# Token rows of a mixture of experts: read from a DRAM buffer sorted by block, in place of one-hot matmuls, with three weight places and 16 KB weight rows

## The chip, the cores and the metric

The kernel runs on one core of a Trainium2 chip (trn2). The metric is device time in microseconds of one execution. The profile shows one execution of its own. Its engines are PE (TensorE), DVE (VectorE), ACT (ScalarE), POOL (GpSimd) and SP (SyncE, which only issues transfers here). Sixteen DMA engines carry the transfers of all queues.

## What is computed

One layer of a diffusion backbone: three token mixers over 512 latent and 256 context tokens of width 1024, and then, for the 512 latent tokens, a mixture of 32 SwiGLU experts. The router picks one of 4 groups and 2 experts of its 8 for each token. This is the part that matters (weights are fp32: gate and up 1024x512 and down 512x1024 for each expert, 6.29 MB together, 201 MB for all):

```python
def expert_block(args):
    xblk, e = args
    a = jax.nn.silu(xblk @ w_gate[e]) * (xblk @ w_up[e])
    return a @ w_down[e]
...
y = jax.ops.segment_sum(yb * buf_w[:, None], buf_tok, num_segments=n_tok + 1)[:n_tok]
...
xl = xl + mod_l[5] * hier_moe(hl, *moe_w)
return rmsnorm(xl, g_final)
```

## The kernel before

It is written engine by engine, with semaphores by hand. Up to the experts it runs the mixers (until about 1248 us), then a second RMSNorm, the routing and the expert loop.

**Ahead of the loop.** PE transposes the normalised tokens h2T back into rows ("htok", 8 tiles of 128x512), and ACT copies them into h2tok. h2tok is then split exactly into three bf16 parts: ACT casts the high part (L1398) and the middle one (L1403), POOL subtracts (L716, L720), DVE does the last two subtractions (L1945). Meanwhile DVE works the routing out (L1902 to L1969): the experts of each token, a table of 33 block numbers (the first block of each expert, `table`), and `idx`, the place of each of the 1024 assignments in a list of blocks of 64 rows. Each expert has at least one block; there are at most 48 blocks, and 33 with these inputs.

**The expert loop.** PE, ACT and DVE each run an outer loop over 16 pairs of experts, with two bodies written out (par 0 and 1), and in each body an inner loop over the blocks of the expert, whose bounds are read from `table` (two value loads for each expert on each of the three engines). PE in one block: 16 matmuls for gate and 16 for up (L1138), half of the rows' k tiles to the upper half of the bank; 48 matmuls that gather half of the next block's token columns with a one-hot matrix and the three bf16 parts (L1116); 4 transposes of the activation (L1145), when DVE has it (a_ok); the other 48 gather matmuls; 16 matmuls with down (L1155). ACT: copies the lower half of gate out of the bank (L1421), Silu (L1423), the lower half of up (L1425), the two gathered halves (L1409), the two lower halves of y (L1431), and it issues the y write of the block to DRAM (L1433). DVE: builds the one-hot matrix for the block after next (L1976, L1983, L1984), adds gate's halves (L2002), up's (L2004), multiplies (L2007), copies the transposes (L2009), adds y's halves (L2014).

SP's queue: the weights of experts 0 and 1 are loaded ahead of the loop (L523, L528) into two sets of three places of 2 MB; those of expert e+2 each follow when the matmuls of expert e have read the place (L537). A place is laid out with 128 consecutive weight rows across the partitions, so that each row of the transfer is 2 KB (gate, up) or 4 KB (down).

**After the loop.** When the last y write has landed, ACT says so (L1436). POOL then loads mod_out and g_last and issues 8 indirect gathers of y rows, 2 for each tile of 128 tokens (L729). DVE combines them in four passes for each tile (L2029 to L2032), ACT makes the norm (L1439, L1440), DVE scales (L2022), and POOL writes the tile (L734).

**At the start.** POOL zeroes the 16 blocks of y_scr that may stay unused with 16 writes of 256 KB (L591), and waits for them before it spills x to DRAM (L601).

## Time and profile before

| | us |
|---|---|
| median of 3 runs | 1882.49 (1879.73 to 1892.58) |
| the profiled execution | 1888.39 |
| its span, first to last instruction | 1886.6 |
| mean granted TensorE clock | 0.933 of 2.4 GHz |

Busy shares of the span are: PE 85%, PE's weight loads 58%, DVE 51%, POOL 25%, ACT 23%. Durations below are of the profiled execution, and its times run from the start of its span. A busy share is a mean over stages with different limits, so a stage is read by its own windows, and a wait by the order of time around it. "Issue to landing" is the time from the instruction that issues a transfer to its completion.

### The profile page before, as it was taken

To read this page: it belongs to the slowest core of one execution; us is meant where nothing else is said; L and a number is where in the kernel's file an instruction comes from. 1 tells how busy PE (TensorE), PEld (TensorE's weight loads), DVE (VectorE), ACT (ScalarE), POOL (GpSimd) and SP (SyncE) were. 2 spreads that over 40 slices of the span, in tenths; PEclk is the share of its full clock that TensorE was granted. 3 is DMA by queue.
4 is the path that set the end of the run, shared out by engine and by line. 5 is a ranking of instruction groups with operands and counts; after the bars stand their busy time and mean duration, and the time that the engine had idled before them with its cause. 6 is when DMAs were issued, how large, how long until landed. Compare 5 with 4: busy or idle time off the path is not lost.

```text
span 1886.6 us, 25618 instructions
## 1 busy us (share of the span) xinstructions
PE 1603.2 (85%) x10029; PEld 1099.1 (58%) x10030; DVE 963.2 (51%) x1498; ACT 433.2 (23%) x822; POOL 468.5 (25%) x309
## 2 busy tenths in 40 slices
PE   5899998969999997756699898894998989899890
PEld 4888644648787883444587576674444444444440
DVE  2479702573436674449749899435332333333335
ACT  2122203422002123520200100023223232322321
POOL 4213101143653312435644353603000000000002
PEclk9899999989999998869899999897999999999995
DMA  8502212001222115420136235265999999999974
GB/s 298 179 6 85 90 45 78 12 1 45 89 90 80 57 45 125 119 69 0 45 92 188 89 112 167 93 223 134 376 396 397 396 397 396 395 396 352 397 283 161
DMA packets 156785, 330.00 MB, mean 175 GB/s; under 512 B 4124, under 2 KB 29068, under 8 KB 156464
## 3 DMA queue, kind: packets, MB, share of 16 engines
q1 hardware_dynamic: 122112, 280.12, 40.3%
q0 software_dynamic: 7008, 27.76, 5.2%
q10 hardware_dynamic: 27600, 21.24, 3.7%
q8 instruction: 43, 0.70, 0.2%
q14 instruction: 22, 0.18, 0.0%
HBM read 311.98 MB, written 17.13 MB: 174 GB/s over the span
## 4 chain that ended last, share of the span: by engine, by line
PE 58%; DVE 19%; ACT 7%; DMA 6%; issue 5%; ACTq 2%; POOL 2%; SPq 0%; DVEq 0%; POOLq 0%
PE bank L818 25%; PE bank L1155 6%; PE bank L1138 6%; PE bank L862 4%; DMA arena<-a_scr 4%; DVE arena L1830 3%; PE bank L1116 3%; PE bank L894 3%; PE bank L881 2%; POOL arena L662 2%; DVE w_high L1459 1%; PE bank L802 1%; DVE arena L2004 1%; DVE arena L2007 1%; PE bank L1145 1%
## 5 line engine op out<-in xcount | busy, mean ns | idle before, releaser
L551 POOL TENSOR_TENSOR ring_low<-arena,w_high 128x1024 fp32r<-128x1024 f32 x104 | 262.4, 2527 | 364.7 <-DVE w_high L1459 364.7
L1138 PE MATMUL bank<-arena 128*64 128x512 f32 x1056 | 232.2, 592 | 1.1 <-ACT arena L1409 1.1
L818 PE MATMUL bank<-hT_low,w_high 128*128 128x512 f32 x576 | 227.0, 394 | 0.0
L1459 DVE CAST w_high<-arena 128x1024 fp32r<-128x1024 f32 x104 | 96.9, 938 | 134.8 <-PE bank L818 97.2
L1138 PEld LDWEIGHTS bank<-arena 128*64 128x64 f32 x1056 | 75.5, 137 | 151.6 <-issue 150.4
L818 PE MATMUL bank<-h_high,w_high 128*128 128x512 f32 x384 | 151.9, 396 | 1.4 <-DVE hT_low L1505 0.9
L818 PE MATMUL bank<-h_high,ring_low 128*128 128x512 f32 x384 | 150.3, 391 | 0.0
L1557 DVE SCALAR_TENSOR_TENSOR arena<-arena,vec 128x512 f32<-128x512 f32 (+1 forms) x156 | 133.5, 856 | 5.5
L725 POOL DMA_DIRECT2D arena<-mod_scr x1 | 0.6, 563 | 543.2 <-ACT ms L1436 543.2
L1116 PEld LDWEIGHTS bank<-arena 128*128 128x128 bf16 x3264 | 111.3, 102 | 39.9 <-issue 39.4
L1116 PE MATMUL bank<-arena 128*128 128x64 bf16 x3264 | 116.3, 199 | 12.4 <-DVE arena L1983 12.4
L1155 PE MATMUL bank<-arena 128*64 128x512 f32 x528 | 124.2, 613 | 0.0
L818 PEld LDWEIGHTS bank<-hT_low,w_high 128*128 128x128 f32 x576 | 110.3, 191 | 22.4 <-issue 0.2
L2014 DVE TENSOR_TENSOR arena<-bank,arena 64x512 f32<-64x512 f32 x66 | 42.2, 677 | 125.2 <-ACT arena L1431 125.2
L894 PE MATMUL bank<-arena 128*128 128x257 f32 x288 | 68.3, 399 | 23.8 <-DVE arena L1637 19.2
L1218 ACT ACTIVATE arena<-bank 128x512 f32<-128x512 f32 (+1 forms) x52 | 35.7, 691 | 212.3 <-PE bank L818 212.3
L862 PE MATMUL bank<-arena 128*128 128x512 f32 x192 | 82.8, 593 | 0.0
L818 PEld LDWEIGHTS bank<-h_high,w_high 128*128 128x128 f32 x384 | 72.7, 189 | 16.2 <-issue 1.8
L818 PEld LDWEIGHTS bank<-h_high,ring_low 128*128 128x128 f32 x384 | 72.6, 189 | 15.6
L894 PEld LDWEIGHTS bank<-arena 128*128 128x128 f32 x288 | 57.4, 201 | 35.9 <-DVE arena L1637 20.4
L1830 DVE SCALAR_TENSOR_TENSOR arena<-arena,csil 128x128 f32<-128x128 f32 x168 | 75.1, 447 | 6.0
L818 PE MATMUL bank<-br_high,w_high 128*128 128x512 f32 x192 | 77.4, 403 | 0.0
(393 smaller groups left out, 2791.4 us busy)
## 6 DMA issues: line engine op xcount, KB each, us to landing
arena<-in_w_exp_gate_dram SPq DMA_DIRECT2D x32, 2048.0 KB, 14.8
arena<-in_w_exp_up_dram SPq DMA_DIRECT2D x32, 2048.0 KB, 17.7
arena<-in_w_exp_down_dram SPq DMA_DIRECT2D x32, 2048.0 KB, 14.4
arena<-in_w_in_dram SPq DMA_DIRECT2D x22, 2048.0 KB, 7.7
arena<-in_w_ada_dram SPq DMA_DIRECT2D x6, 2048.0 KB, 8.6
arena<-in_w_branch_dram SPq DMA_DIRECT2D x6, 2048.0 KB, 8.4
arena<-in_w_ada_dram ACTq DMA_DIRECT2D x24, 512.0 KB, 5.3
y_scr<-arena ACTq DMA_DIRECT2D x33, 256.0 KB, 5.8
```

Of the source, the lines that this page charges most:

```text
L551: g.tensor_tensor(raw_tile(u, ring_low), raw_tile(u), w_high[u % NHI].bitcast(f32), ALU.subtract).then_inc(w_lo, 1)
L662: g.tensor_tensor(decay[i % 2][:, d], decay[i % 2][:, d], mask[:, None, :].to_broadcast([P, SH, P]), ALU.subtract).then_inc(dmask, 1)
L818: ins = mm(bk(gi)[:, 0:n_tok], a[:, k, :], b, start=k + j == 0, stop=(k, j) == (KT - 1, 2))
L862: ins = mm(bk(gi)[:, :], tok, ring[n % NW][:, k, :], start=k == 0, stop=k == KT - 1)
L894: ins = mm(bank[(4, 6, 7)[n % 3]][:, 0:HD + 1], attn[u % 2][:, cc, P * i:P * i + P], vone[:, cc, (HD + 1) * h:(HD + 1) * (h + 1)], start=j ...
L1116: ins = mm(bank[(0, 5)[half]][:, BS * (m % 4):BS * (m % 4) + BS], part[:, i, P * m:P * m + P], onehot[:, i, :], start=i + j == 0, stop=(i, ...
L1138: ins = mm(bank[1 + j][at:at + BS, :], xg[:, k, :], w[:, k, :], start=k < 2, stop=k >= KT - 2)
L1155: ins = mm(bank[3 + half][BS * odd:BS * odd + BS, :], aT[:, f + odd, :], w[:, f + odd, 512 * half:512 * half + 512], start=f == 0, stop=f ...
L1459: v.tensor_copy(w_high[u % NHI], raw_tile(u)).then_inc(w_hi, 1)
L1557: ins = v.scalar_tensor_tensor(a, src[:, j:j + w], tap(j), a, ALU.mult, ALU.add)
L1830: ins = v.scalar_tensor_tensor(o, w[:, k, :], csil[:, k, 0:1], o, ALU.mult, ALU.add)
L2014: v.tensor_tensor(y_sb[0:BS, 512 * half:512 * half + 512], bank[3 + half][0:BS, :], y_low[0:BS, 512 * half:512 * half + 512], ALU.add).the ...
```

## The change

- The three bf16 parts, the one-hot matrices and the gather matmuls go. ACT copies htok into h2tok with the columns in another order (by_row); POOL then scatters the rows of h2tok into a DRAM buffer `blk_scr` in the order of the blocks: 8 indirect DMAs of 128 rows, once.
- For each block, ACT issues two loads of 64 half rows (2 KB each) from `blk_scr` two blocks ahead (load_rows). PE transposes them with 4 transposes, ACT copies the columns out of the bank (take_columns). The result of the block is written over its rows in `blk_scr`.
- Weights have three sets of places (NGRP = 3). Expert 2's gate is loaded after stat2, its up after htok, its down after the scatters. The layout of a place changes from `(k p) n` to `(p k) n`: each partition reads 16 KB in one piece, and the columns of x and of the activation are ordered to match.
- ACT and DVE run one loop over all blocks and read the table once. PE keeps a loop per expert.
- ACT's Silu is written twice, to both halves of the partitions; DVE's product reads both halves of up from the bank in one pass of 128x512. The 4 transposes of the activation become 4 matmuls with `fold`, which also add the halves. DVE multiplies y by mod_out in the block (one more pass of 64x1024), and mod_out is loaded ahead of the loop; the final combination has two passes in place of four.
- The zero fill covers all 49 blocks (12.8 MB) in one transfer, issued after h_back (about 226 us), and only the scatter waits for it. The 16 writes at the start and their wait go.

```diff
-            for j in range(NE, MAXB):
-                pool.dma_start(y_scr[j], zero_src[0:BS, :]).then_inc(y_zero, 16)
...
-            pool.wait_ge(y_zero, 16 * (MAXB - NE))
-
...
             pool.wait_ge(h_back, 1)
+            pool.dma_start(blk_scr.rearrange("b s d -> s b d"), zero_src[0:BS, None, :].to_broadcast([BS, MAXB + 1, D])
+                           ).then_inc(y_zero, 16)
...
+            def load_expert(e, j, s):
+
+                src, kk = ((w_exp_gate[0][e], KT), (w_exp_up[0][e], KT), (w_exp_down[0][e], DE // P))[j]
+                sp.dma_start(slot9[s].rearrange("p (k n) -> p k n", k=kk), src.rearrange("(p k) n -> p k n", p=P)
+                             ).then_inc(expert_in[s], 16)
...
+            sp.wait_ge(stat2, 1)
+            load_expert(2, 0, first_slot[2])
+            sp.wait_ge(gemm_done, place[("htok", 7)] + 1)
+            load_expert(2, 1, first_slot[2] + 1)
+            sp.wait_ge(sorted_out, 16 * 2 * NC_LAT)
+            load_expert(2, 2, first_slot[2] + 2)
...
+            def reload_expert(e, par):
+
+                before = sp.value_load(table[0:1, bass.ds(e - (NGRP - 1), 1)], min_val=1, max_val=MAXB)
+                for j, done in enumerate((gate_mm, up_mm, y_mm)):
+                    sp.wait_ge(done, before)
+                    load_expert(e, j, first_slot[par] + j)
...
+            pool.wait_ge(y_zero, 16)
+            pool.wait_ge(idx_ok, 1)
+            rows_scr = blk_scr.rearrange("b s d -> (b s) d")
+            for i in range(NC_LAT):
+                pool.wait_ge(act_read, read_no[place[("htok", 2 * i + 1)]][1])
+                for j in range(2):
+                    g.indirect_dma_start(out=rows_scr, in_=h2tok[:, i, :], in_offset=None,
+                                         out_offset=bass.IndirectOffsetOnAxis(ap=idx[:, 2 * i + j:2 * i + j + 1], axis=0),
+                                         bounds_check=MAXB * BS - 1).then_inc(sorted_out, 16)
...
+                    pe.wait_ge(x_blk_in, blk * 32 + 64)
+                    last_of(rows_to_columns(), x_tr)
+                    pe.wait_ge(a_ok, blk + 1)
+                    for f in range(DE // P):
+                        ins = mm(bank[6][:, BS * f:BS * f + BS], act_tok[:, P * f:P * f + P], fold, start=True, stop=True)
+                    last_of(ins, a_tr)
...
+            with act.Fori(0, n_blocks, 1) as blk:
+                act.wait_ge(gate_mm, blk + 1)
+                A(gate_sum[0:BS, :], bank[1][BS:2 * BS, :], ACT.Copy).then_inc(gate_lo, 1)
+                act.wait_ge(gate_ok, blk + 1)
+                for odd in range(2):
+                    A(gate_act[BS * odd:BS * odd + BS, :], gate_sum[0:BS, :], ACT.Silu).then_inc(sg_ok, 1)
+                take_columns(blk + 1)
+                load_rows(blk + 2)
+                act.wait_ge(y_mm, blk + 1)
+                act.wait_ge(y_out, blk * 16 + 16)
+                for half in range(2):
+                    A(y_low[0:BS, 512 * half:512 * half + 512], bank[3 + half][BS:2 * BS, :], ACT.Copy).then_inc(y_lo, 1)
+                act.wait_ge(y_sum, blk + 1)
+                act.dma_start(blk_scr[blk], y_sb[0:BS, :]).then_inc(y_out, 16)
...
+            with dve.Fori(0, n_blocks, 1) as blk:
+                dve.wait_ge(gate_lo, blk + 1)
+                v.tensor_tensor(gate_sum[0:BS, :], bank[1][0:BS, :], gate_sum[0:BS, :], ALU.add).then_inc(gate_ok, 1)
+                dve.wait_ge(up_mm, blk + 1)
+                dve.wait_ge(sg_ok, blk * 2 + 2)
+                v.tensor_tensor(act_tok.rearrange("s (f p) -> s p f", p=P), bank[2][:, :].rearrange("s (p f) -> s p f", p=P),
+                                gate_act.rearrange("s (p f) -> s p f", p=P), ALU.mult).then_inc(a_ok, 1)
```

## Rows read from the trace of the kernel before

**Rows 1.** The page, part 2: GB/s moved in 40 slices of 47.2 us.
```profile
GB/s 298 179 6 85 90 45 78 12 1 45 89 90 80 57 45 125 119 69 0 45 92 188 89 112 167 93 223 134 376 396 397 396 397 396 395 396 352 397 283 161
```

**Rows 2.** Windows of the expert loop and of three blocks in it.
```profile
core 0: us, PE busy (x) PEld busy (x) DVE busy (x) ACT busy (x) POOL busy (x), PEclk, DMA share, GB/s
1316.30:1842.00 525.70, 474.48 (x4884) 231.19 (x4884) 165.09 (x328) 159.32 (x261) 0.00 (x0) 0.97 0.99 375
1541.67:1558.35 16.68, 14.01 (x150) 6.74 (x148) 5.04 (x10) 6.12 (x9) 0.00 (x0) 1.00 1.04 396
1558.35:1572.99 14.64, 14.02 (x151) 6.74 (x149) 5.04 (x10) 3.67 (x7) 0.00 (x0) 1.00 1.04 397
1716.35:1734.41 18.06, 15.60 (x151) 7.60 (x148) 5.04 (x10) 6.12 (x9) 0.00 (x0) 0.91 1.03 381
```

**Rows 3.** The gate weights' loads by tile, issued 1320 to 1700 us.
```profile
DMA to landing us min/median/max: 10.2/16.3/19.3
```

**Rows 4.** Order of time in one block: start, duration, engine, line [idle before].
```profile
1544.03 0.50 ACTq L1433 DMA_DIRECT2D y_scr<-arena  x1
1547.08 1.28 ACT L1421 ACT_TABLE_LOAD   x1 [4.03 <-issue]
1548.37 0.59 ACT L1421 ACTIVATE arena<-bank 64x512 f32<-64x512 f32 x1
...
1548.98 1.28 ACT L1423 ACT_TABLE_LOAD   x1
...
1550.28 0.63 ACT L1423 ACTIVATE arena<-arena 64x512 f32<-64x512 f32 x1
...
1552.88 0.66 PE L1145 MATMUL bank<-ident,arena 128*128 128x128 f32 x4 [2.67 <-DVE arena L2007]
...
1553.57 0.42 DVE L2009 COPY arena<-bank 128x256 f32<-128x256 f32 x1 [0.75 <-PE bank L1145]
1554.87 3.65 PE L1155 MATMUL bank<-arena 128*64 128x512 f32 x16
```

**Rows 5.** Groups by line in the loop: busy us, mean ns | idle before.
```profile
L1421 ACT ACT_TABLE_LOAD x16 | 20.5, 1283 | 61.7 <-issue 61.7
```

**Rows 6.** Order of time in the routing.
```profile
1283.88 3.44 POOL L716 TENSOR_TENSOR arena<-arena 128x512 f32<-128x512 f32 x3 [7.92 <-ACT arena L1398]
...
1285.12 1.11 DVE L1914 TENSOR_TENSOR arena<-arena 128x32 f32<-128x32 f32 x1
...
1308.01 0.17 DVE L1969 CAST idx<-arena 128x8 uint32<-128x8 f32 x1
```

**Rows 7.** The tile y_scr: its gathers (ns min/median/max), and landings of its transfers.
```profile
L729 POOL DMA_INDIRECT arena<-y_scr,idx x8: 1007/1019/1106, 1849.6 to 1859.0; - x8
...
DMA to landing us min/median/max: 2.9/5.9/18.6
```

**Rows 8.** The issues of transfers: KB each, median us from issue to landing.
```profile
y_scr<-arena ACTq DMA_DIRECT2D x33, 256.0 KB, 5.8
...
y_scr<-arena POOLq DMA_DIRECT2D x16, 256.0 KB, 11.5
...
arena<-y_scr,idx POOLq DMA_INDIRECT x8, 5.8
```

**Rows 9.** Order of time after the loop: two of a tile's four passes.
```profile
1862.38 1.28 DVE L2030 SCALAR_TENSOR_TENSOR arena<-arena 128x1024 f32<-128x1024 f32 x1
...
1863.70 1.22 DVE L2031 TENSOR_TENSOR arena<-arena 128x1024 f32<-128x1024 f32 x1
```

**Rows 10.** Order of time between two blocks of one expert, on ACT.
```profile
1704.08 0.50 ACTq L1433 DMA_DIRECT2D y_scr<-arena  x1
1705.37 0.59 ACT L1421 ACTIVATE arena<-bank 64x512 f32<-64x512 f32 x1 [2.27 <-PE bank L1138]
```

**Rows 11.** Windows in which rows of 16, 2 and 4 KB move, columns as above.
```profile
40.00:44.00 4.00, 2.81 (x23) 2.41 (x22) 2.22 (x1) 1.05 (x2) 0.00 (x0) 1.00 1.05 435
1254.00:1266.00 12.00, 12.00 (x69) 8.56 (x67) 6.02 (x4) 0.69 (x1) 0.00 (x0) 1.00 1.05 387
1294.00:1298.00 4.00, 1.22 (x4) 0.93 (x4) 2.89 (x8) 3.67 (x7) 3.04 (x3) 0.50 1.04 421
```

More of the change, by code:

```diff
@@ L353, in build @@
         b_route = area(38492, 36)
[L355 to L357 removed]
         xltok = area(44904, NC_LAT, D)
[L359 to L360 removed]
+        mod_out = area(43000, D)
+        g_last = area(32768, D)
         TMP = 42600
@@ L541, in _ @@
+            with sp.Fori(1, NE // NGRP, 1) as ep:
+                for par in range(NGRP):
+                    reload_expert(NGRP * ep + par, par)
+            for e in range(NE // NGRP * NGRP, NE):
+                reload_expert(e, e % NGRP)
         @block.gpsimd
@@ L1160, in _ @@
+            with pe.Fori(0, NE // NGRP, 1) as ep:
+                for par in range(NGRP):
+                    expert(NGRP * ep + par, par, ep)
+            for e in range(NE // NGRP * NGRP, NE):
+                expert(e, e % NGRP, e // NGRP)
         @block.scalar
@@ L1388, in _ @@
                     A(gsc, gsc, ACT.Exp).then_inc(gexp_ok, 1)
-                if q == Q_EXP + 1:
                     act.wait_ge(topexp_pre, 1)
                     A(etmp, etmp, ACT.Exp).then_inc(topexp_ok, 1)
-                if q < 8:
-                    i, half = q // 2, q % 2
-                    at = slice(512 * half, 512 * half + 512)
-                    src = got("htok", q)
-                    A(h2tok[:, i, at], src[:, :], ACT.Copy).then_inc(act_read, 1)
-                    act.wait_ge(act_read, read_no[place[("htok", q)]][1])
-                    A(parts[0][:, i, at], h2tok[:, i, at], ACT.Copy).then_inc(split_hi, 1)
@@ L1399, in _ @@
-                if q >= 2:
-                    i, half = (q - 2) // 2, q % 2
-                    at = slice(512 * half, 512 * half + 512)
-                    act.wait_ge(split_lo, q - 1)
-                    A(parts[1][:, i, at], h2tok[:, i, at], ACT.Copy).then_inc(split_mid, 1)
-            act.wait_ge(table_ok, 1)
-            def take_gathered(n, half):
-                act.wait_ge(gather_mm, n * 2 + (half + 1))
-                A(xg[:, 4 * half:4 * half + 4, :].rearrange("p k s -> p (k s)"), bank[(0, 5)[half]][:, 0:4 * BS],
-                  ACT.Copy).then_inc(xg_ok, 1)
@@ L1434, in _, with load_rows @@
-            n_blocks = act.value_load(table[0:1, NE:NE + 1], min_val=NE, max_val=MAXB)
+                i, half = q // 2, q % 2
+                src = got("htok", q)
+                A(by_row(h2tok, i, half).rearrange("p b f -> p f b"), src[:, :].rearrange("p (f b) -> p f b", b=KT),
+                  ACT.Copy).then_inc(act_read, 1)
+            def load_rows(n):
+                for half in range(2):
+                    act.dma_start(x_tok[BS * half:BS * half + BS, :], blk_scr[n][:, 512 * half:512 * half + 512]
+                                  ).then_inc(x_blk_in, 16)
```

257 lines of the change are left out of this document (86 added, 171 removed).

## The prediction

> **What bounds the kernel now.** I read the page first: the last quarter of the 40 slices moves 396 GB/s in nearly every slice [rows 1], and that quarter is the expert loop, which the windows view puts at 1316.3 to 1842.0 us, 525.7 us for 33 blocks of 64 rows [rows 2]. A full transfer queue suggests a transfer bound, so I looked next for who waits. The weights do not: from issue to landing a gate load takes 10.2 to 19.3 us [rows 3], while its place was freed by the gate matmuls of the expert two before, some 28 us ahead of its use (two blocks less 3.4), so PE never stands for weights. The order of time of one block shows the real chain. The gate and up matmuls end 6.9 us in; PE then needs the activation, and in the block at 1541.67 it gets it only at 1552.88, after a stand of 2.67 us [rows 4]. What is late there is ACT: it issues the y write, reads two table values, and then pays two table loads of 1.28 us, one ahead of the gate copy and one ahead of Silu [rows 4]. There are 16 such pairs in the loop, one for each even expert [rows 5]. A block without them takes 14.64 us, one with them 16.68 us, and 18.06 us where the stand is followed by a stretch at the lower clock level (mean granted clock 0.91) [rows 2]. With 18 blocks at 14.64 (block 0 has its loads behind it before its gate matmuls end), the other 15 average (525.7 - 263.5)/15 = 17.5 us: 0.8 above the clean 16.68, which is what the clock takes. So the loop is bound by PE plus ACT's lateness, with the transfers about 5% behind it: one expert is 6.29 MB of weights and 0.26 MB of y, 6.55/396 = 16.5 us, against a mean block of 15.9.
>
> **Before the loop.** Three things change. (a) The splitting of h2tok into three bf16 parts goes. POOL's subtractions take 1.15 us each and slow small DVE operations beside them: L1914 on 32 elements takes 1.11 us there [rows 6]. There are nine such slow ones, 0.7 to 1 us too long each, and DVE's own two subtractions (L1945) go too, as long as POOL's. I take 9.5 us off idx, 1308.2 [rows 6] to 1298.7 (bounds 6 and 10). ACT's copies into the permuted h2tok are on strided rows, but the last is needed only by the last scatter. (b) Eight scatters follow idx on POOL's queue. The eight gathers at the end are their nearest row: starts from 1849.6 to 1859.0, 1.3 us apart [rows 7], so the last is issued at 1308 and, at the 5.8 us of a gather [rows 8], lands at 1314. But expert 1's weights and now expert 2's gate and up are also queued (10.5 MB from 1274.6), so some 4 MB of these share the engines with the scatters' 4.2 MB: I take 1320 (bounds 1314 and 1324). Everything waits for them: SP's load of down(2), ACT's row loads, PE. (c) Two row loads, four transposes and one ACT copy: 1 us of issue, 3 to 6 us to land (a lone y write of twice the size lands in 2.9 [rows 7], one among weights in 5.8 [rows 8]), 1.4 us for the rest: 8 us. The loop starts at 1328 (1322 to 1333) in place of 1316.3: 11.7 us later.
>
> **Zero fill.** The 16 writes at the start (4.2 MB, 11.5 us each to land [rows 8]) compete with x and ctx; 12.8 MB are now written behind h_back, where the page's slices 5 to 8 move little and POOL's next transfer is wanted some 75 us later. I take a gain of 1.5 us (0 to 5); the fill is hidden by that idle stretch, and would cost up to its 30 us if it had no such cover.
>
> **The block after.** Removed from PE: both gathers (1.57 + 1.56 us); added: 4 transposes (0.66) and 4 matmuls with fold for 4 transposes. But PE's work is not the chain; ACT's is. From the start of the gate matmuls, with rows' durations: y copies and sums end at 2.25 (the y write was issued at 2.36 [rows 4]); the new product with mod_out, one pass of 64x1024, costs 1.22 as L2031 does [rows 9]; write issued 3.65 to 4.15. Between that issue and the gate copy there were 0.79 us at most where no table value is read between [rows 10]; I take 0.35, load at 4.5, copy at 5.8 to 6.4, second load to 7.7, two Silus (0.63 each, overlapping) to 8.85, product to 9.55, fold 0.5, DVE copy 0.43, y matmuls (3.5 us) from 10.6 to 14.1.
>
> This has two table loads in every block, which is a choice. In the trace they stand only in the first of the two loop bodies: there ACT arrives either from the routing (Exp's table) or from Silu's, so neither is certain, and even Copy loads one. The new loop is a single body with the same two ways in, so I expect 33 pairs in place of 16. The clock cost stays: PE stands about 2.1 us before fold (transposes end at 7.55) and 0.6 after it, against 2.67 now, but in every block. I take 0.9 a block, near the 0.8 above; bounds 0.4 and 1.9 (the difference between 16.68 and 18.06 and a little). So 15.0 us a block, from 14.5 to 16.0, and 1.7 for a cold start.
>
> By the Trainium skill (ScalarE: Activation LUTs, What ACT_TABLE_LOAD costs) each switch of set costs 2.66 us with its drain. The trace has the next ACTIVATE 1.30 us after the load's start [rows 4], so the page does not agree here; by it a block would take 17.7 us.
>
> **The transfers after.** A weight row is 16 KB where it was 2 KB (gate, up) or 4 KB (down). The windows have 387 GB/s where only 2 KB rows move, 421 with 4 KB rows, and 435 in the stretch in which the 16 KB rows of x_scr are written [rows 11]. I take 430 (420 to 435). Per expert 6.29/430 + y 0.26/421 + rows 0.26/387 = 14.6 + 0.6 + 0.7 = 15.9 us. Only 29 experts are left to load inside the loop: 462 us from the first release (1328 + 5), so the last weights are there near 1797 and the transfers alone would let y end at 1801. PE: 1328 + 1.7 + 33 x 15.0 = 1824.7. PE's chain stays the bound, and the faster transfers are hidden behind it. The skill (DMA: Bandwidth & Descriptors, Where 436 GB/s comes from) puts the ceiling of the fabric at 435 GB/s; the 435 of the window agrees.
>
> **The tail.** Now 1886.6 - 1842.0 = 44.6 us. Added: the product, 1.3. Removed: mod_out's load from POOL's queue, 1.3 with its half megabyte, and of each of four tiles two of four passes: 0.78 + 1.28 + 1.22 + 1.22 = 4.5 becomes 2.6 [rows 9], 7.7 in all, as DVE sets this stretch. 36.9 us.
>
> **Sum.** 1824.7 + 36.9 - 1.5 = 1860.1 of span, 26.5 below 1886.6. The profiled run took 1888.4, 5.9 above the median of the runs shown: 1888.4 - 26.5 - 5.9 = 1856 us.
>
> **Rivals**, in the same terms.
> Transfers bound: if ACT loads no tables in the loop, a block is 12.6 us (product at 6.9 when up ends, then as above) and the loop follows the transfers, y ending at 1801: 1832 us. For it: the order of loads is the builder's, and half the bodies have none. Against: the reason above. 0.15.
> No better rate: at the present 396 GB/s an expert takes 6.82/396 = 17.2 us, 29 take 499, y ends near 1838, and the total is 1869 us. Against it the three windows. 0.10.
> Clock in every block: 14.1 + 1.9 = 16.0 a block, 1887 us, no change. For it: a stand in every block. 0.15.
> Row loads late, the one that ends slower. They wait in ACT's queue beside 16 KB rows. They are issued about 10.5 us into a block and wanted 6.9 into the next, so up to L = 11 us from issue to landing is free; beyond about 13 PE stands ahead of its transposes, and since ACT issues the next loads only after them, a block becomes about L + 2. The y write takes 2.9 us more among weight rows than alone [rows 7, 8]; if that grows eightfold with the row, L is over 20. If the queues take turns by the row, each of the 16 engines has 8 of the 128 rows to move and 0.6 us of a 16 KB row (430/16 GB/s) before each: L is 5 + 3 = 8, and I take this. It decides from L = 14. At L = 15: 17 a block, 1922 us. The trace shows no small transfer for long beside 16 KB rows, so it keeps 0.08. The skill (DMA: Bandwidth & Descriptors, Queues, rings and completion order) says that an engine changes between rows of the queue only after a whole packet, which speaks for it.
> Table switches of 2.66 us: 33 x 2.7 more, 1945 us. 0.02.
>
> **How the numbers follow.** My forecast, a block of 14.5 to 15.6 us, has 0.50 and holds 1840 to 1876. Range 1832 to 1888: it leaves out the last two rivals, half of the first, and some of the fourth. A measurement of this kernel tells about 1% from no change, so the marks are 1864 and 1901. Faster: two thirds of the forecast and the first rival, 0.50. Same: the rest of the forecast, the second and most of the third, 0.37. Slower: 0.13.
>
> **What would show it.** ACT_TABLE_LOAD 66 times in the loop right; blocks of about 15 us; PE waiting for DVE's product ahead of the fold matmuls and nowhere for weights or rows; over 410 GB/s in the loop; the first gate matmul near 1328; 37 us after the last y matmul. A share of DMA waits on PE, rows landing after 11 us, or blocks over 16 us would make it wrong.

## The result, and the profile after

The changed kernel takes 1932.93 us (median of 4 runs, 1930.49 to 1935.55), the kernel before 1884.99 us beside it. The ratio is 1.025, 95% interval 1.021 to 1.029: slower, where 1856 us was forecast. The profiled execution has a span of 1933.7 us, against 1886.6, and a mean granted clock of 0.908.

The windows of the loop and of one block in it, columns as in [rows 2]:

```profile
1331.20:1894.80 563.60, 460.42 (x1979) 184.96 (x1980) 150.76 (x195) 200.21 (x263) 0.00 (x0) 0.89 0.91 355
1553.98:1571.04 17.06, 13.88 (x63) 5.45 (x61) 4.64 (x6) 6.09 (x8) 0.00 (x0) 0.90 1.02 405
```

The spans differ by 47.1 us, and that splits at the ends of the loop. It starts at 1331.2 in place of 1316.3: 14.9 later. It takes 563.6 in place of 525.7: 37.9 longer. What comes after it takes 38.9 in place of 44.6: 5.7 less. PE is busy 460 us of the loop where it was busy 474 [rows 2], so the change did take work off PE, and the loop became longer. The mean clock of the loop fell from 0.97 to 0.89.

The order of time in the block from 1553.98, to set beside [rows 4]: start, duration, engine, line, idle before.

```profile
1553.96 7.05 PE L1139 MATMUL bank<-arena 128*64 128x512 f32 x32
...
1556.20 1.22 DVE L1981 TENSOR_TENSOR arena<-arena 64x1024 f32<-64x1024 f32 x1
1557.58 0.56 ACTq L1432 DMA_DIRECT2D blk_scr<-arena  x1
...
1558.46 1.28 ACT L1421 ACT_TABLE_LOAD   x1 [3.12 <-issue]
1559.76 0.59 ACT L1421 ACTIVATE arena<-bank 64x512 f32<-64x512 f32 x1
1560.37 1.28 ACT L1424 ACT_TABLE_LOAD   x1
...
1560.94 0.66 PE L1119 MATMUL bank<-ident,arena 128*128 128x128 f32 x4
...
1561.66 0.63 ACT L1424 ACTIVATE arena<-arena 64x512 f32<-64x512 f32 x1
...
1562.32 0.63 ACT L1424 ACTIVATE arena<-arena 64x512 f32<-64x512 f32 x1
...
1562.97 1.03 DVE L1971 TENSOR_TENSOR arena<-bank,arena 128x512 f32<-128x512 f32 x1 [1.91 <-ACT arena L1424]
1564.07 1.10 PE L1145 MATMUL bank<-arena 128*128 128x64 f32 x8 [2.47 <-DVE arena L1971]
1565.21 0.42 DVE L1974 COPY arena<-bank 128x256 f32<-128x256 f32 x1 [1.20 <-PE bank L1145]
1565.88 5.33 PE L1154 MATMUL bank<-arena 128*64 128x512 f32 x16 [0.71 <-DVE arena L1974]
```

Read it from the bottom. The 16 y records take 5.33 us where they took 3.65 in [rows 4]. PE came to them by way of a 2.47 us stand, and the product it waited for stood behind two table loads. Windows of that stretch:

```profile
1562.50:1565.86 3.36, 1.10 (x8) 0.98 (x9) 1.46 (x2) 1.04 (x2) 0.00 (x0) 1.00 0.98 418
1565.90:1569.26 3.36, 3.36 (x8) 1.07 (x10) 0.00 (x0) 0.00 (x0) 0.00 (x0) 0.50 1.02 363
1569.30:1571.00 1.70, 1.70 (x10) 0.63 (x8) 0.00 (x0) 0.00 (x0) 0.00 (x0) 1.00 1.10 387
```

The clock is at 0.50, the 1.2 GHz level ("the half clock" below), from the first y matmul for 3.36 us, then at 2.4 GHz again. It does so in the same place in every block but the first, 32 of 33, and from block 5 on the starts are 17.03 to 17.10 us apart. The loop of the kernel before has only 8 such falls. By groups of instructions in the loop, both loads are there 33 times, where [rows 5] had 16:

```profile
L1421 ACT ACT_TABLE_LOAD x33 | 42.3, 1283 | 100.6 <-issue 82.1 <-DVE arena L1981 18.5
...
L1424 ACT ACT_TABLE_LOAD x33 | 42.3, 1283 | 0.6
```

And PE's waits from 1380 to 1890 us (what it waited for: us, times, longest) hold no transfer:

```profile
PE bank L1145 <- DVE arena L1971: 73.9, 30, 2.5
PE bank L1154 <- DVE arena L1974: 20.6, 29, 0.7
```

The transfers, in the view of the issues (KB each, median us from issue to landing), answer to [rows 8]:

```profile
blk_scr<-arena POOLq DMA_DIRECT2D x1, 12544.0 KB, 66.4
...
arena<-blk_scr ACTq DMA_DIRECT2D x70, 128.0 KB, 8.2
blk_scr<-arena ACTq DMA_DIRECT2D x33, 256.0 KB, 8.3
```

### The profile page after: what moved, and what is told of

Its sections match the earlier page's. It is cut to its first block, busy times and chain, and to the rows that moved or that the text cites. A ratio compares the mean times of both kernels' runs of the same rounds, so it can differ in the third digit from the quotient of the medians.

```text
span 1933.7 us, 18793 instructions
## 1 busy us (share of the span) xinstructions
PE 1589.6 (82%) x7033; PEld 1054.9 (55%) x7034; DVE 933.8 (48%) x1348; ACT 467.8 (24%) x805; POOL 454.1 (23%) x288
## 4 chain that ended last, share of the span: by engine, by line
PE 40%; issue 34%; DVE 15%; DMA 6%; ACT 2%; POOL 2%; SPq 0%; DVEq 0%; ACTq 0%; POOLq 0%
PE bank L825 24%; PE bank L869 4%; DMA arena<-a_scr 3%; DVE arena L1828 3%; PE bank L901 3%; PE bank L888 2%; POOL arena L670 2%; DVE w_high L1457 1%; PE bank L809 1%; PE bank L787 1%; DVE arena L1854 1%; DMA arena<-in_w_ada_dram 1%; DVE arena L1696 1%; DVE br_high L1461 1%; DVE arena L1784 1%
## 5 line engine op out<-in xcount | busy, mean ns | idle before, releaser
L1139 PE MATMUL bank<-arena 128*64 128x512 f32 x1056 | 235.7, 598 | 1.1 <-ACT arena L1409 1.1
L1154 PE MATMUL bank<-arena 128*64 128x512 f32 x528 | 174.6, 819 | 23.6 <-DVE arena L1974 23.6
L1139 PEld LDWEIGHTS bank<-arena 128*64 128x64 f32 x1056 | 84.7, 138 | 145.7 <-issue 144.2
L1977 DVE TENSOR_TENSOR arena<-bank,arena 64x512 f32<-64x512 f32 x66 | 42.3, 678 | 207.5 <-ACT arena L1430 207.5
L1154 PEld LDWEIGHTS bank<-arena 128*64 128x64 f32 x528 | 53.7, 186 | 120.0 <-issue 120.0
L1145 PE MATMUL bank<-arena 128*128 128x64 f32 x264 | 37.3, 285 | 79.6 <-DVE arena L1971 79.6
L1430 ACT ACTIVATE arena<-bank 64x512 f32<-64x512 f32 x66 | 35.6, 588 | 255.5 <-PE bank L1154 255.5
L1968 DVE TENSOR_TENSOR arena<-bank,arena 64x512 f32<-64x512 f32 x33 | 22.5, 683 | 135.4 <-ACT arena L1421 135.4
L1145 PEld LDWEIGHTS bank<-arena 128*128 128x128 f32 x264 | 32.7, 195 | 87.5 <-DVE arena L1971 87.5
## 6 DMA issues: line engine op xcount, KB each, us to landing
blk_scr<-arena POOLq DMA_DIRECT2D x1, 12544.0 KB, 66.4
```

Of the source, the lines that this page charges most:

```text
L1139: ins = mm(bank[1 + j][at:at + BS, :], xg[:, k, :], w[:, k, :], start=k < 2, stop=k >= KT - 2)
L1145: ins = mm(bank[6][:, BS * f:BS * f + BS], act_tok[:, P * f:P * f + P], fold, start=True, stop=True)
L1154: ins = mm(bank[3 + half][BS * odd:BS * odd + BS, :], aT[:, f + odd, :], w[:, f + odd, 512 * half:512 * half + 512], start=f == 0, stop=f ...
L1977: v.tensor_tensor(y_sb[0:BS, 512 * half:512 * half + 512], bank[3 + half][0:BS, :], y_low[0:BS, 512 * half:512 * half + 512], ALU.add).the ...
```

## The experiments

Two questions: what makes a block 17.07 us long, and how long would it be without that. "After" below is the changed kernel; a block's length is the distance between the first gate matmuls of two blocks, counted from block 0. A stand is time in which PE waits. Weights are in stock as long as PE never waits for them. Edits are shown in part, with "..." where lines are left out.

### e1: Silu's table ahead of the loop

```
-            A(ms[:, 4:8], ms[:, 4:8], ACT.Copy).then_inc(y_out, 16)
+            A(ms[:, 4:8], ms[:, 4:8], ACT.Silu).then_inc(y_out, 16)
```

> The changed kernel with one word altered: the small ScalarE pass just ahead of the loop over blocks uses Silu in place of Copy, so that Silu's table is already there at the head of the loop and neither of the two table loads of a block (1.28 us each) is made. Theory A (the two loads make TensorE stand 2.5 us before the fold, and this stand brings the half clock that each block has): both go, a block falls from 17.07 us by 2.6 us of loads and by some 2 us of clock, to about 13 us, and then the weights bound it: 6.8 MB a block at 405 to 435 GB/s, 15.6 to 16.8 us for each expert that is not there at the start; loop about 470 to 500 us, whole kernel 1835 to 1865 us. Theory B (the half clock has nothing to do with the stand): block 14.5 us with the clock still at 0.89, kernel about 1850 to 1860, told from A by the granted clock of the loop. Theory C (the transfers already set the 17.07 us of a block): no change, 1925 to 1935.

Measured: 1886.34 us, 1.001 of before (0.999 to 1.003), 47 below after. No table load is left in the loop. Blocks 2 to 8 take 13.57 us, the clock at 1.00. Then the stock of weights is used up and blocks take 16.7 to 17.0 us, because PE waits for transfers (from 1480 to 1680 us: us, times, longest):

```profile
PE bank L1139 <- DMA arena<-in_w_exp_up_dram: 24.0, 12, 2.0
PE bank L1139 <- DMA arena<-in_w_exp_gate_dram: 11.2, 12, 1.0
```

So theory A holds for the block, 17.07 to 13.57, and misses the sum by 21 us: an expert takes 16.93 us of transfers, more than the 15.6 to 16.8 that it had, and the loop 515 us. The expert with two blocks (23 and 24) gives the transfers one block's time, and three more blocks run at 13.57. After was thus 0.1 us away from a second bound that none of its own waits shows.

### e2: the same for the kernel before

The same one-word edit in its line 1414.

> The kernel before with the same one word altered ahead of its loop. Its trace shows a pair of table loads only where the loop over an expert's blocks is entered the first way (16 pairs). Theory A: the blocks with the pair (16.7 to 18 us) fall to the length of those without (14.64 us), less where the weights then bound it (6.8 MB at 387 to 421 GB/s: 16 to 17 us an expert); kernel 1845 to 1880. If the weights of 2 and 4 KB runs already bound the loop of before: within 3 us of 1885.

Measured: 1874.88 us, 0.9946 (0.9925 to 0.9967) of before, 11 us less. 14.64 us a block in stock, 16.55 us an expert once PE waits for weights. The kernel before had its table loads and its transfers nearly in balance, as its mean block of 15.9 us said.

### e3: long matmuls in the stand

```
                     last_of(rows_to_columns(), x_tr)
+                    for k in range(6):
+                        mm(bank[5][BS * (k % 2):BS * (k % 2) + BS, :], ident[:, 0:BS], xltok[:, 0, 0:512], start=True, stop=True)
```

> The changed kernel, table loads kept, with six more matmuls in each block (512 columns, 0.43 us each, into a PSUM bank that nobody reads) where TensorE stands 2.5 us before the fold. Nothing of the computation changes. Theory A (the stand brings the half clock): the clock stays at 1.0 through the block, the y matmuls take 3.3 us in place of 5.1, block about 15.2 to 15.5 us, kernel 1870 to 1885. Theory B (the half clock comes from something else, such as how much is run or moved in a block): block 17 us or more, kernel 1930 or above. Theory C (the transfers set the block): 1930, with TensorE waiting for weights that it did not wait for before.

Measured: 1890.47 us, 1.002 of before (1.0007 to 1.0034), 42 below after, with more work and both table loads kept. A block is 15.58 us. The same stretch of the block in the order of time:

```profile
1543.48 2.80 PE L1144 MATMUL bank<-arena,ident 128*64 128x512 f32 x12
...
1546.21 1.11 PE L1147 MATMUL bank<-arena 128*128 128x64 f32 x8
...
1548.02 3.65 PE L1156 MATMUL bank<-arena 128*64 128x512 f32 x16 [0.71 <-DVE arena L1976]
```

The y matmuls are back at 3.65. The time is 5 us above theory A's range, as the block is. The clock of the loop, 1400 to 1600 us, in e3 (first fence) and in after:

```profile
1400.00:1600.00 200.00, 190.73 (x928) 79.39 (x926) 59.09 (x77) 79.26 (x104) 0.00 (x0) 1.00 1.01 398
```
```profile
1400.00:1600.00 200.00, 161.84 (x708) 64.63 (x705) 55.73 (x72) 73.12 (x96) 0.00 (x0) 0.91 1.01 400
```

This run also measures the block with the clock taken out: 15.58 us (the six fillers end 0.2 us late), not 14.1.

### e4: the product in plain order

```
-                v.tensor_tensor(act_tok.rearrange("s (f p) -> s p f", p=P), bank[2][:, :].rearrange("s (p f) -> s p f", p=P),
-                                gate_act.rearrange("s (p f) -> s p f", p=P), ALU.mult).then_inc(a_ok, 1)
+                v.tensor_tensor(act_tok, bank[2][:, :], gate_act, ALU.mult).then_inc(a_ok, 1)
```

> The changed kernel with the product of gate and up written in plain order in place of the order f p (the columns of the activation then stand in the wrong order for the rows of the down weights, which alters values alone). The product should take 0.69 us in place of 1.03. Theory 'the path adds up': each block 0.34 us shorter, 16.7 us, kernel 11 us faster (1920). Theory 'the block is held at one length by the return of the half clock': the block stays 17.07 us to 0.05, or jumps by far more than 0.34 us once it comes free, and the kernel stays at 1931 or falls by tens of us.

Measured: 1907.37 us, 1.011 (1.008 to 1.014), 26 below after for 0.34 us less a block. About four of five blocks take 16.5 to 16.8 us and the fifth 15.04 us, at full clock. So both theories were half right: the path does add up (17.07 - 0.34 = 16.73), and the half clock, which came in every block, now misses every fifth. A small saving ahead of a clock that repeats can be worth twice its sum (33 x 0.34 = 11).

### e17: the delay alone, no table load

e1, and three Silu passes more:

```
+                for spare in (area(41936, DE)[0:BS, :], area(41936, DE)[BS:2 * BS, :], y_low[BS:2 * BS, 0:DE]):
+                    A(spare, gate_sum[0:BS, :], ACT.Silu)
                 for odd in range(2):
```

> As e1_silu_table_first, with three more Silu passes of 0.63 us over the gate ahead of the two that count, into places that nobody reads: 1.9 us of delay on ScalarE, about what the two table loads put on the path of the changed kernel (its fold starts 1.81 us later in a block than in e1), and no table load. Theory A' (the loads matter only by the time for which they hold TensorE off long matmuls): the half clock comes back in every block, the y matmuls take 4.8 us, block 13.57 + 1.89 + 1.7 = 17.1 us, kernel 1928 to 1936, as the changed kernel. If the table loads as such bring the half clock (or the clock has nothing to do with this stretch): block 15.5 us with the clock at 1.0, kernel 1885 to 1892, as e3_filler_in_stand.

Measured: 1932.37 us, 1.0255 (1.022 to 1.029): after's time, block 17.02 to 17.05 us.

```profile
1507.27 1.11 PE L1145 MATMUL bank<-arena 128*128 128x64 f32 x8 [2.43 <-DVE arena L1973]
...
1509.09 5.35 PE L1154 MATMUL bank<-arena 128*64 128x512 f32 x16 [0.71 <-DVE arena L1976]
```

There is no table load in this loop, and the half clock is back: the table loads matter by their length alone. With e3, that settles the first question: 1.9 us of lateness on ACT costs 3.5 us a block, 1.8 directly and 1.7 by the clock.

### e5, e6, e7: what the transfers cost

e1 is bound by transfers at 16.93 us an expert; these three are e1 and vary what is moved. e5 reads the weights in the old layout:

```
-                sp.dma_start(slot9[s]..., src.rearrange("(p k) n -> p k n", p=P)
+                sp.dma_start(slot9[s]..., src.rearrange("(k p) n -> p k n", p=P)
```

> The changed kernel with Silu's table there from the start (run e1_silu_table_first) and, beside that, the weights read in the old layout, 2 KB and 4 KB rows in place of 16 KB and 16 KB (the weights then meet the wrong columns of x and of the activation, which alters values alone). In e1 a block took 13.57 us while the stock of three experts lasted and 16.93 to 17.0 us once TensorE waited for the weights. Theory R (16 KB rows do run faster, at 430 GB/s, and it is the row loads and the y write, 0.52 MB a block, that cost 2.3 us of transfer time): the old layout takes 15.8 us of weights (e2: 16.55 less 0.7 of y write), 18.1 us an expert, kernel 1910 to 1920. Theory W (within the loop 16 KB rows are no faster than 2 and 4 KB, about 400 GB/s for all): 16.9 us an expert, kernel 1880 to 1890.

e6 cuts row loads and y write to two rows, e7 the row loads only:

```
-                    act.dma_start(x_tok[BS * half:BS * half + BS, :], blk_scr[n][:, 512 * half:512 * half + 512]
+                    act.dma_start(x_tok[BS * half:BS * half + 2, :], blk_scr[n][0:2, 512 * half:512 * half + 512]
...
-                act.dma_start(blk_scr[blk], y_sb[0:BS, :]).then_inc(y_out, 16)
+                act.dma_start(blk_scr[blk][0:2], y_sb[0:2, :]).then_inc(y_out, 16)
```

> As e1_silu_table_first, with the transfers of a block cut to two rows each (two token rows read in each half, two rows of y written; the rest of x and of y stays as it was in memory, so it leaves out the rows of the computation). Same number of transfers, 0.02 MB in place of 0.52 MB. Theory R (weights alone run at 430 GB/s): 14.6 to 14.9 us an expert, kernel 1820 to 1835. Theory W (about 400 GB/s for weights in the loop whatever goes beside them): 15.7 us an expert, kernel 1850 to 1860. If the number of transfers counts and not their bytes: 16.9 us, kernel 1883.

> As e6_two_row_transfers, but y is written whole (256 KB) and only the token rows are cut to two in each half. The difference to e6 is the price of the y write, that to e1_silu_table_first the price of the row loads. If price goes by bytes, each is half of the difference between e6 and e1: under theory R (2.3 us for both) 15.8 us an expert and 1850 to 1860; under theory W (1.3 us for both) 16.3 us and 1865 to 1875.

Measured, an expert where PE waits for weights, and the kernel: e5 17.76 us, 1904.38 us; e7 15.46 us, 1832.63 us; e6 1820.87 us, with nearly all blocks at 13.57, so that its rate comes from the window 1480 to 1680:

```profile
1480.00:1680.00 200.00, 180.02 (x874) 77.65 (x872) 68.25 (x88) 51.05 (x87) 0.00 (x0) 0.99 1.01 428
```

Theory R holds in its mechanism: 16 KB rows run at 428 GB/s in the loop, 6.29/428 = 14.7 us of weights an expert. The long rows are worth 17.76 - 16.93 = 0.83 us an expert, less than theory R had (e5 ends 6 us below its range). The y write costs 15.46 - 14.7 = 0.8 us. The row loads, of the same size, cost 16.93 - 15.46 = 1.47 us, nearly twice as much. Theory R took them as equal by bytes, and so e7 is 17 us faster than its range.

### e11, e12, e15: why the row loads cost that

e11 is e1, reads 64 rows of 4 KB in one transfer, and frees the product from its order with a strided stationary operand in the fold:

```
-                for half in range(2):
-                    act.dma_start(x_tok[BS * half:BS * half + BS, :], blk_scr[n][:, 512 * half:512 * half + 512]
+                act.dma_start(x_tok[0:BS, :], blk_scr[n]).then_inc(x_blk_in, 16)
...
-                for c in range(4):
-                    ins = tr(bank[0][:, P * c:P * c + P], x_tok[:, P * c:P * c + P], ident[:, :])
+                for c in range(KT):
+                    ins = mm(bank[0][:, BS * c:BS * c + BS], x_tok[0:BS, P * c:P * c + P], ident[0:BS, 0:BS], start=True, stop=True)
...
-                        ins = mm(bank[6][:, BS * f:BS * f + BS], act_tok[:, P * f:P * f + P], fold, start=True, stop=True)
+                        ins = mm(bank[6][:, BS * f:BS * f + BS], act_tok.rearrange("s (p f) -> s f p", p=P)[:, f, :], fold, ...
...
-                v.tensor_tensor(act_tok.rearrange("s (f p) -> s p f", p=P), bank[2][:, :].rearrange("s (p f) -> s p f", p=P),
-                                gate_act.rearrange("s (p f) -> s p f", p=P), ALU.mult).then_inc(a_ok, 1)
+                v.tensor_tensor(act_tok, bank[2][:, :], gate_act, ALU.mult).then_inc(a_ok, 1)
```

> The changed kernel with Silu's table there from the start (e1: 13.57 us a block with weights in stock, 16.93 us an expert when it waits for them), with two edits. The token rows of a block are read as 64 rows of 4 KB in one transfer, in place of two transfers of 64 rows of 2 KB, and turned by eight small matmuls with the identity in place of four transposes. And the product of gate and up is written in plain order, the fold taking each fourth column as its stationary operand, which gives the right order again. While weights are in stock: 0.34 us less for the product, 0.1 to 0.3 us more for the eight matmuls, block 13.3 to 13.6 us. When it waits for them: e7 puts the row loads at 16.93 - 15.46 = 1.47 us for 0.26 MB, the y write (4 KB rows) at about 0.8 us. If the 2 KB rows make the price: 16.1 to 16.3 us an expert, kernel 1862 to 1872. If reading these rows costs that in any form: 16.9 us, kernel 1883.

Measured: 1921.82 us, 1.019 (1.015 to 1.023). It said nothing of transfers, since PE never waited for one: its blocks take 16.6 to 16.9 us, and one in seven 15.17. It missed for another reason:

```profile
1541.29 2.00 PE L1119 MATMUL bank<-ident,arena 64*128 64x64 f32 x16
...
1543.22 2.08 PE L1145 MATMUL bank<-arena 128*128 128x64 f32 x8
...
1546.01 5.08 PE L1154 MATMUL bank<-arena 128*64 128x512 f32 x16 [0.71 <-DVE arena L1970]
```

The eight small matmuls take 2.0 us where the four transposes took 0.66, and the fold 2.08 where it took 1.10: its weight load takes 327 ns with the stride and 191 without. PE hardly stands here (0.71 us), there is no table load, and the half clock is back in six blocks of seven. So it is not a stand as such: in these runs the fall comes after a long stretch in which PE waits or is busy with small f32 matmuls. From the end of the last up matmul to the first y matmul it is 3.05 us in e1 (no fall in the blocks with weights in stock), 4.5 in e4 (four of five), 4.6 in e11, 4.9 in after (every block but the first). e3 has 5.1 us there, with long matmuls in it, and no fall.

Two runs described below keep this from being a rule. e9 has no 512-column matmul there for 6.4 us, but 96 bf16 matmuls, and its clock never falls in the loop. e15 has only 3.05 us there, and its clock falls at the y matmuls in 13 blocks running, in which PE also waited for weights between gate and up. One block of e9 (first fence) and one of e15:

```profile
1519.79 7.04 PE L1138 MATMUL bank<-arena 128*64 128x512 f32 x32
1526.76 3.11 PE L1116 MATMUL bank<-arena 128*128 128x64 bf16 x48
1529.70 0.71 PE L1145 MATMUL bank<-ident,arena 128*128 128x128 f32 x4
1530.25 3.06 PE L1116 MATMUL bank<-arena 128*128 128x64 bf16 x48
1533.24 3.65 PE L1155 MATMUL bank<-arena 128*64 128x512 f32 x16
```
```profile
1536.75 3.63 PE L1139 MATMUL bank<-arena 128*64 128x512 f32 x16
1542.01 3.65 PE L1139 MATMUL bank<-arena 128*64 128x512 f32 x16 [1.63 <-DMA arena<-in_w_exp_up_dram]
1545.59 0.66 PE L1119 MATMUL bank<-ident,arena 128*128 128x128 f32 x4
1546.91 1.10 PE L1145 MATMUL bank<-arena 128*128 128x64 f32 x8 [0.66 <-DVE arena L1971]
1548.72 5.35 PE L1154 MATMUL bank<-arena 128*64 128x512 f32 x16 [0.71 <-DVE arena L1974]
```

e1 has waits of the same size, and its clock falls three times. So what fills the stretch and what came before it count too, and what exactly decides stays open.

The Trainium skill (TensorE: Matmul & The Clock Gate, Loop structure matters more than you think) has matmuls lose the clock to long waits for DMA. e15 agrees with it; in after the fall has another cause: PE waited for no transfer and never for more than 2.5 us.

e12 is e1 with that one transfer of 64 rows of 4 KB going to a place of its own; e15 is e1 with both row loads reading x:

```
-                for half in range(2):
-                    act.dma_start(x_tok[BS * half:BS * half + BS, :], blk_scr[n][:, 512 * half:512 * half + 512]
-                                  ).then_inc(x_blk_in, 16)
+                act.dma_start(x_rows[BS:2 * BS, :], blk_scr[n]).then_inc(x_blk_in, 16)
```
```
-                    act.dma_start(x_tok[BS * half:BS * half + BS, :], blk_scr[n][:, 512 * half:512 * half + 512]
+                    act.dma_start(x_tok[BS * half:BS * half + BS, :], x[0][0:BS, 512 * half:512 * half + 512]
```

> As e1_silu_table_first (13.57 us a block with weights in stock, 16.93 us an expert when it waits for them), with the token rows of a block read as 64 rows of 4 KB in one transfer into a place of their own that nobody reads, in place of two transfers of 64 rows of 2 KB. TensorE goes on with the old content of x, so the gathering of x is left out of the computation; all else is as in e1. e11 joined this to other edits that made the block too long to wait for weights, and so left the price of the row loads open. If the 2 KB rows make the 1.47 us: the row loads then cost about what the y write costs (0.8 us), 16.2 us an expert, kernel 1855 to 1865. If reading these rows costs that in any form: 16.9 us, 1880 to 1887.

> As e1_silu_table_first (16.93 us an expert when it waits for weights, of which the row loads are 1.47 us), with the two row loads of a block reading the first 64 rows of the input x, always the same, in place of the block's rows in blk_scr; the gathering of x is left out. Number, size and form of the transfers are those of e1. If it is reading back what lies in blk_scr (written shortly before by the fill, the scatters and the y writes beside it) that costs: about 0.8 us for the row loads, 16.2 us an expert, kernel 1855 to 1865. If any small read into 64 partitions beside 16 KB weight rows costs that: 16.9 us, 1880 to 1887.

Measured: e12 1892.42 us, 16.8 to 17.4 us an expert; e15 1884.68 us, 17.0 us an expert. A block with the half clock would be 13.57 + 1.7 = 15.3 us in e15, so its falls do not set that 17.0. Longer rows and another source do not lower the price. Open is what makes it; reads into 64 partitions as against 128 were not tried.

### e8, e9, e10, e13, e14: half of the change on the kernel before

e7 shows what is good in the change: long weight rows without row loads. That can be had with the one-hot matmuls. e8 is e2 with these edits, where by_row is the changed kernel's view of the columns in the order (b f), used in all the copies and subtractions that split x:

```
-                sp.dma_start(slot6[s]..., src.rearrange("(k p) n -> p k n", p=P)
+                sp.dma_start(slot6[s]..., src.rearrange("(p k) n -> p k n", p=P)
...
-                            ins = tr(bank[6][:, P * f:P * f + P], act_tok[:, P * f:P * f + P], ident[:, :])
+                            ins = tr(bank[6][:, P * f:P * f + P], act_tok.rearrange("s (p f) -> s f p", p=P)[:, f, :], ident[:, :])
...
-                    A(h2tok[:, i, at], src[:, :], ACT.Copy).then_inc(act_read, 1)
+                    A(by_row(h2tok, i, half).rearrange("p b f -> p f b"), src[:, :].rearrange("p (f b) -> p f b", b=KT), ...
...
```

> The kernel before with Silu's table there ahead of the loop (e2_before_silu_table_first: 14.64 us a block while the stock of two experts lasted, 16.55 us an expert once TensorE waited for the weights; 1874.9 us) and the 16 KB weight rows of the changed kernel, with the columns of x ordered to match where x is split and those of the activation where it is transposed. It keeps the one-hot matmuls and needs no row loads. Theory R: 14.6 us of weights and 0.7 to 1.2 us of y write, 15.3 to 15.8 us an expert, kernel 1845 to 1858. Theory W: 15.7 plus 0.7, no gain over 16.55 us, kernel 1870 to 1876. It is a version that may beat both kernels.

Measured: 1854.75 us, 0.984 (0.982 to 0.986). All blocks but one at 14.73 us, PE waits for no weights. Only the start is 6 us late. e9 tries to be rid of that by a stride in the gather's stationary operand:

```
-                                     part[:, i, P * m:P * m + P], onehot[:, i, :],
+                                     part.rearrange("p i (f b) -> p i b f", b=KT)[:, i, m, :], onehot[:, i, :],
```

> As e8_before_silu_16kb_rows (1854.75 us; loop from 1322.1 us, 14.73 us a block), but the parts of x are written in plain order, as in the kernel before, and TensorE takes each eighth column of them as its stationary operand in the gather. In e8 the writes in the order of the rows made the copies of x 1.03 us each and the loop start 6 us later than in e2. If a stationary operand with a stride loads as fast as a plain one (0.10 us for 128 columns): loop from 1316 us, block 14.7 us, kernel 1847 to 1851. If it loads at half the speed: 96 loads a block of 0.1 us more, up to 4 us a block on the path, kernel 1900 or more.

Measured: 1922.28 us, 1.020 (1.016 to 1.025). The loop starts at 1316.5, and a block takes 16.94 us. Groups of the loop, 1480 to 1680 us, in e9 and in e13 (below), which has the plain operand:

```profile
L1116 PEld LDWEIGHTS bank<-arena 128*128 128x128 bf16 x1110 | 70.1, 169 | 9.7 <-issue 9.7
```
```profile
L1121 PEld LDWEIGHTS bank<-arena 128*128 128x128 bf16 x1344 | 42.0, 98 | 11.5 <-issue 11.4
```

The Trainium skill (TensorE: Matmul & The Clock Gate, LDWEIGHTS (loading the stationary operand)) gives a load's time by the number of its columns, P / 1.2 ns, which makes an estimate of 107 ns for 128. The plain operand is near it with 98 ns, the strided one is not, with 169 ns, and the measurement decides.

e10 puts after's tail and its product in the loop on e9:

```
-                        act.wait_ge(y_ok2, blk * 2 + 4)
+                        act.wait_ge(y_sum, blk + 1)
...
+                        v.tensor_tensor(y_sb[0:BS, :], y_sb[0:BS, :], mod_out[0:BS, :], ALU.mult).then_inc(y_sum, 1)
```

> e9_split_reads_strided and in addition the tail of the changed kernel: y is multiplied by the output modulation in the loop (one more DVE pass of 1.22 us a block) and the last passes over the gathered rows are two in place of four. In the traces of before and after, the time from the end of the loop to the end of the span is 44.6 us and 38.9 us. Theory: the pass in the loop has 9 us of slack on DVE before y_sb is wanted again and delays only the y write, so the block stays at e9's length; kernel 5 to 6 us below e9, 1842 to 1846. If the pass delays the DVE work that the next block's activation waits for: up to 1.2 us a block, kernel 1880.

Measured: 1926.7 us against 1922.3, which lies within the spread of their runs. The time after the loop falls by 6.8 us, blocks grow from 16.94 to 17.2 us on average. e13 is e8 with the order made by PE's write into PSUM:

```
-                    ins = tr(bk(gi)[:, P * m:P * m + P], h2T[:, 4 * half + m, P * i:P * i + P], ident[:, :])
+                    ins = tr(bk(gi)[:, :].rearrange("p (b f) -> p f b", b=KT)[:, 16 * m:16 * m + 16, :],
+                             h2T[:, 4 * half + m, P * i:P * i + P], ident[:, :])
```

> e8_before_silu_16kb_rows (1854.75 us, loop from 1322.1 us, 14.73 us a block) with the order of the rows made where TensorE writes the transposes of x into PSUM (each transpose writes eight runs of 16 columns), so that ScalarE copies runs of 64 columns to runs of 64 in place of writing each element eight apart (1.03 us in e8, 0.6 us for a plain copy in the kernel before). If a strided PSUM write costs TensorE nothing: loop from 1317 to 1319 us, kernel 1849 to 1852. If it slows the transposes as the strided stationary operand slowed its load in e9: up to 5 us later, 1855 to 1860.

Measured: 1847.85 us, 0.982 (0.977 to 0.986): the fastest of the kernels that compute everything, 35 us below the kernel before beside it and 85 below after. ACT's copies are at 0.58 us again, the 32 transposes take 4.6 us where the kernel before has 4.3, the loop starts at 1315.4, and it moves 429 GB/s at a clock of 1.00:

```profile
1400.00:1600.00 200.00, 191.90 (x1978) 91.84 (x1976) 68.14 (x136) 49.39 (x95) 0.00 (x0) 1.00 1.01 429
```

> e13_split_order_in_psum and the tail of the changed kernel. e10 put that tail on e9: the end after the loop was 6.8 us shorter, but blocks were up to some tenths of a us longer (17.1 in place of 16.94 us), and nothing was won. Here a block has the weights in stock by a small margin. If the longer blocks come from the y write that now lands 1.3 us later: 33 blocks by 0 to 0.2 us, kernel 0 to 6 us below e13. If the DVE pass holds up the activation as well: above e13.

e14 (e13 with e10's edit) takes 1870.92 us, 0.992 (0.989 to 0.995), 23 above e13. Most blocks are 15.1 to 16.1 us, three 17.5 and more. (In the profiled execution the loop also starts 4.8 us later, at 1320.3; why is open.) The first engine to look at is not DVE:

```profile
1555.53 1.22 DVE L2024 TENSOR_TENSOR arena<-arena 64x1024 f32<-64x1024 f32 x1
1556.91 0.51 ACTq L1439 DMA_DIRECT2D y_scr<-arena  x1
...
1558.94 0.59 ACT L1427 ACTIVATE arena<-bank 64x512 f32<-64x512 f32 x1 [4.26 <-issue]
```

The y write waits in ACT's queue for the product, and the gate copy waits behind the write: it starts 5.35 us after the y copies, 4.50 in e13. A DVE pass with slack of its own costs what the queue behind its reader had.

## Why the prediction was wrong

Against the span: forecast 1860.1, measured 1933.7, 73.6 us apart. The step that failed is the sum of a block, 14.1 us of path and 0.9 of clock = 15.0 us: it measured 15.4 and 1.7, 17.07 us. Both terms were too small, the path by more than the clock. The chain that it named, ACT with two table loads, was the right one.

- **Start, 4.7 us of it.** Forecast 1328 less 1.5, measured 1331.2. idx came at 1297.5 (1298.7), the last scatter was issued at 1307.8, the rows were in place at 1319.3 (1320): right. The first row loads then took until 1329.0 for load and wait, 9.7 us in place of the 3 to 6 taken. Of the 1.5 us of the zero writes nothing was left at the loop; the fill took 66.4 us and not 30, under the same cover.
- **The path of a block, 1.3 us, some 42 us of it.** A block is 2.07 us longer than forecast, 67 us in all. Two table loads in every block: right, all 66 of them, and the order up to the end of the second load (7.67 us in, 7.7 forecast) to a few hundredths. After it the terms were too small: the two Silus 1.3 where an overlap was taken (0.12 more), the product 1.03 for 0.69 (0.34, the strided write), the fold 1.10 for 0.5 (0.60), hand-overs 0.24. That makes 1.3: y starts at 11.9, not 10.6, and would end at 15.4, not 14.1. e3 confirms it (15.58, of which 0.2 are its fillers), and so does e4 for the product. With this alone the forecast would have been 1856 + 42 = 1898 us, outside its range.
- **The clock, 0.8 us a block, some 25 us of it.** "I take 0.9 a block, near the 0.8 above" measured 1.7. The 0.8 was a mean over 15 blocks, in whose loop the clock fell 8 times: 15 x 0.8 / 8 = 1.5 us a fall. Each had a block without a pair behind it; the new loop has none of those. With a stand in every block the fall came in every block but the first, at the same place. That was the rival "Clock in every block" in mechanism; its price of 1.9 was near, its base of 14.1 was not: 15.4 + 1.7 = 17.1.
- **What covered this before.** The gathers, 3.1 us of PE work a block, were costed at nothing lost when removed, as PE's work "is not the chain". True, but they stood in the stretch where PE waits for ACT. e3 puts other work there and wins 42 us; and e2, e8, e9 and e13, which keep the gathers and have no table loads, have no fall in the loop. That the gathers themselves would do it in the changed kernel was not tried.
- **The transfers.** Forecast 15.9 us an expert, measured 16.93. Weights 14.7 (14.6): right, and so was the landing of the row loads beside 16 KB rows, 8.2 us (8). The y write 0.8 for 0.6, the row loads 1.47 for 0.7. "The faster transfers are hidden behind it" was true at 17.07 us a block by 0.1; at the forecast's 15.0 the transfers would have been the bound, and e1 shows the result, 1886 us, where the first rival, with the same table loads gone, had 12.6 us a block and 1832 us. The forecast could be met by no repair of the clock alone.
- **The tail, 2.0 us.** 38.9 for 36.9; DVE's first pass over gathered rows starts 7.4 us after the first gather's issue.

Sum: 4.7 + 66.9 + 2.0 = 73.6 us.

## What to carry to other kernels

Work taken off an engine that waits anyway brings nothing, and can take from TensorE what kept its clock: look at what it does between the long matmuls in each turn of a loop, before and after, and price a fall in every turn if one turn in two already shows some. Take the price of a fall from the turns that have one, not from a mean over all. After a named wait, every short pass on the way to the next matmul needs a measured row of its own form: here four small terms made the larger half of the miss. Look at which ScalarE table each way into a loop leaves behind; one word ahead of the loop was worth 47 us here, 11 in the kernel before. And before a win is booked on the critical chain, work out the next bound as carefully as the first, with every small transfer at its own measured price.

## What the runs showed of the hardware

- A stationary operand with a stride loads slower: 169 ns for 98 (bf16, every eighth column, e9), 327 for 191 (f32, every fourth, e11). A strided write of the transposes into PSUM cost nearly nothing (290 ns for 278, e13).
- The two row loads of a block, 0.26 MB read from DRAM, cost 1.47 us of full queues (e1 and e7), the same bytes written 0.8 us (e7 and e6), and as many bytes of 16 KB weight rows 0.6 us (428 GB/s, e6). 64 rows of 4 KB (e12) are no cheaper.
- The half clock can lock to a loop: after and e17 show it in every block but the first, e4 in about four of five, e11 in six of seven. With 96 bf16 matmuls of 64 columns between the long ones it stayed at 1.00 (e9, e13).
- A table load held ACT up for its own 1.28 us and no more in these traces: the next pass starts 1.30 us behind the start of the load (after, 1558.46 and 1559.76).
